# Taps and low parts on VectorE, queries by rows, layer-norm sums by VectorE: one change to a decoder step on eight Trainium2 cores

### Which function is being tuned?

```python
proj = x @ w_in                       # glu | q,k,v | gate | beta, decay | branch gates
u = glu_a * sigmoid(glu_b);  cv = silu(layer_norm(causal_dwconv(u, width 31)));  br_a = cv @ w_conv_out
q, k, v = split(silu(causal_dwconv(qkv, w_short)))          # width 4
q, k = l2_norm(q) * DK**-0.5, l2_norm(k)
o, s = gated_delta_rule(q, k, v, beta, logdecay, s0)         # chunks of 64 tokens, WY form
br_b = (rms_norm(o) * silu(gate)) @ w_dn_out
h = layer_norm(ALPHA * x + (sigmoid(g_a) * br_a + sigmoid(g_b) * br_b) @ w_o)     # ln1
h = layer_norm(ALPHA * h + attention(h @ w_xq, mem_k, mem_v) @ w_xo)             # ln2, 4 heads, 256 memory tokens
y = layer_norm(ALPHA * h + relu(h @ w_ff1)**2 @ w_ff2)                           # ln3
```

### What was edited?

- `copy_out` on ScalarE ends after the three copies into `raw`; `add_taps` on VectorE makes the fourth tap by two `tensor_scalar`.
- VectorE makes the low parts of all eight windows; the memory's chunks 8 to 12 stay with GpSimd.
- silu of a value window is one slice later; `kt` 0 to 3 one slice earlier, `kt` 4 as far behind it as before, one slice more between it and `kf`; one slice more before `xt`, so each slice from there to `mv1` stands one place later; the conv norm's last steps are moved behind two more slices.
- Buffers join the ring one by one: at slots 18, 19, 27, 28, each with its own wait.
- `wt`: each 64x128 product is made as two 64x64 ones.
- `lnst`: VectorE adds the eight blocks of h and squares (four at a time); PE then has 2 products, not 8.
- The queries are one item `xq` by rows; ScalarE copies the rows, PE turns them (`xqt`), VectorE puts the norm in. `sc` 0 to 2 stand together behind it. The second `turn` is one slice later.

```diff
-    + [("mv2", 4), ("xq0", 4), ("xq1", 4), ("mv3", 4), ("xo0", 4), ("xo1", 4), ("ff1", 8)] \
+    + [("mv2", 4), ("xq", 8), ("mv3", 4), ("xo0", 4), ("xo1", 4), ("ff1", 8)] \
...
+JOINS = {FIRST_SLOT["gb"] + 2: 5, FIRST_SLOT["gb"] + 3: 4, FIRST_SLOT["branch_delta"]: 6, FIRST_SLOT["branch_delta"] + 1: 7}
...
-LOW_ON_VECTOR = [0, 1, 4] + list(range(len(WINDOWS) + 5, DENSE + SLOTS - FF_SLOT0))
+LOW_ON_VECTOR = list(range(len(WINDOWS))) + list(range(len(WINDOWS) + 5, DENSE + SLOTS - FF_SLOT0))
...
-PLAN = [("bd", 0, 2), 7, ("bdT", 0, 1), 4, ("bdS", 0, 1), 5, 8, ("kt", 0, 4), 2, ("kt", 4, 5), 2, ("kf", 0, 3), 2, ("kf", 3, 5),
+PLAN = [("bd", 0, 2), 7, ("bdT", 0, 1), 4, ("bdS", 0, 1), 5, 7, ("kt", 0, 4), 2, ("kt", 4, 5), 3, ("kf", 0, 3), 2, ("kf", 3, 5),
...
-        ("kts", 4, 5), 1, ("abc", 13, 15), 2,
+        ("kts", 4, 5), 1, ("abc", 13, 15), 3,
...
-PLAN += [("cvr", 0, 1), ("on", 0, 1), 1, ("cvn", 0, 1), 1, ("cvs", 0, 1), 1, ("cvz", 0, 1), 1, ("onz", 0, 1)]
+PLAN += [("cvr", 0, 1), ("on", 0, 1), 1, ("cvn", 0, 1), 1, ("cvs", 0, 1), 3, ("cvz", 0, 1), ("onz", 0, 1)]
...
-PLAN += [upto("xq0") - 2, ("lnst", 0, 1)]
-PLAN += [upto("xq0") + 2, ("sc", 0, 1)]
-PLAN += [upto("xq1") + 2, ("sc", 1, GROUPS), ("pt", 0, 1), 1, ("pt", 1, GROUPS), 1, ("av", 0, GROUPS), ("aot", 0, GROUPS)]
-PLAN += [upto("ff1") - 6, ("lnst", 1, 2), 7, ("turn", 0, 2)]
+PLAN += [upto("xq") - 6, ("lnst", 0, 1)]
+PLAN += [upto("xq") + 1, ("xqt", 0, 2), 2, ("sc", 0, GROUPS), ("pt", 0, 1), 1, ("pt", 1, GROUPS), ("av", 0, GROUPS), ("aot", 0, GROUPS)]
+PLAN += [upto("ff1") - 6, ("lnst", 1, 2), 8, ("turn", 0, 2)]
...
+    JOIN_WAITS = {4: (("wt", TILES),), 5: (("vt", TILES),), 6: (("ku", CHUNKS), ("sku", 1)), 7: (("u_new", CHUNKS), ("su_new", 1))}
...
-                    for c in range(2):
-                        ins = product(outs[c][:, a:a + CHUNK], kth[half_rows(c), t, h], yinv[half_rows(c), t, h])
+                    for half in range(2):
+                        dims = half_rows(half)
+                        for c in range(2):
+                            ins = product(outs[c][dims, a:a + CHUNK], kth[half_rows(c), t, h, dims], yinv[half_rows(c), t, h])
...
-            for kb in range(KB):
-                ins = product(out[:, 0:2 * TOK], ones_ln, hs[:, kb].rearrange("p s t -> p (s t)"), kb == 0, kb == KB - 1)
+            for half in range(2):
+                ins = product(out[:, 0:2 * TOK], ones_ln, lnp[:, half], half == 0, half == 1)
...
-            A_(dst[:, 0:SPAN], lo[:, 0:SPAN], ACT.Copy, scale=w)
-            A_(dst[:, SPAN:2 * SPAN], hi[:, 0:SPAN], ACT.Copy, scale=w).then_inc(taken[ITEM[name] % 2], 1)
...
+            own.step(V.tensor_copy(r[:, QH + SEQ:2 * QH + SEQ], qhist[:, c]))
+            own.step(V.tensor_scalar(dst[:, 0:SEQ], r[:, QH:QH + SEQ], w, None, mul))
+            own(V.tensor_scalar(dst[:, SEQ:2 * SPAN], r[:, 2 * QH + SEQ:], w, None, mul))
...
+        def ln_sums(n, half):
+
+            dve.wait_ge(S("h_sq"), 2 * n + half + 1)
+            four = hs[:, 4 * half:4 * half + 4].rearrange("p k s t -> p (s t) k")
+            V.tensor_reduce(lnp[:, half], four, X, add).then_inc(S("ln_sums"), 1)
...
+        def xqt_(i):
+
+            if i == 0:
+                return
+            dve.wait_ge(S("gwb"), 1)
+            for half in range(2):
+                blocks = slice(4 * half, 4 * half + 4)
+                a = xqt[:, blocks, 0:TOK]
+                own(TT(a, bc(gwb[:, blocks, 0], TOK), over(lnb[:, 0], 4), mul))
+                rows = bank("xqt", 0).rearrange("p (j b t) -> p b j t", j=4, b=2)[:, half]
+                own.step(TT(a[:, :, 0:OWN], a[:, :, 0:OWN], rows, sub))
+                rows = bank("xqt", 1)[:, 0:2 * P].rearrange("p (j b t) -> p b j t", j=2, b=4)[:, 2 * half:2 * half + 2, :, 0:DEC_SEQ]
+                dst = a[:, :, OWN:TOK].rearrange("p (b j) t -> p b j t", b=2)
+                own(TT(dst, dst, rows, sub))
+                own(TT(a, a, over(lnb[:, 2], 4), mul))
+                STT(a, bc(gwb[:, blocks, 1], TOK), X_DIM ** -0.5, a, mul, add).then_inc(S("xqt_taken"), 1)
```

More of the change, by code:

```diff
@@ L83, in slots_of @@
         return 1
-    return 4 if name in ("ga", "gb", "wo", "ff1") or name[:3] in ("ffr", "ff2") else 2
+    return 4 if name in ("ga", "gb", "wo", "xq", "ff1") or name[:3] in ("ffr", "ff2") else 2
 FF_ORDER = ["ff1", "ffr1", "ff2_0", "ffr2", "ff2_1", "ffr3", "ff2_2", "ff2_3"]
@@ L94 @@
 SLOTS = int(_slots)
-GROWN = FIRST_SLOT["mv0"]
-GROWN_ORDER = list(range(RING, RING + MORE)) + [(GROWN + i) % RING for i in range(RING)]
-BUFFER = [s % RING if s < GROWN else GROWN_ORDER[(s - GROWN) % len(GROWN_ORDER)] for s in range(SLOTS)]
+JOINS = {FIRST_SLOT["gb"] + 2: 5, FIRST_SLOT["gb"] + 3: 4, FIRST_SLOT["branch_delta"]: 6, FIRST_SLOT["branch_delta"] + 1: 7}
+assert len(JOINS) == MORE
+_queue = list(range(RING))
+BUFFER = []
+for _s in range(SLOTS):
+    BUFFER.append(JOINS[_s] if _s in JOINS else _queue.pop(0))
+    _queue.append(BUFFER[-1])
 LOADS = [BUFFER[1:s + 1].count(BUFFER[s]) for s in range(SLOTS)]
@@ L1674, in turned, with scale_columns, f @@
             return f
[L1676 to L1680, removed]
+        def scale_columns(stage, at0):
+            def f(i):
+                if i:
+                    act.wait_ge(S(stage), 2)
+                    src = bank(stage, 1)[:, 0:2 * P].rearrange("p (j b t) -> p b j t", j=2, b=4)[:, :, :, DEC_SEQ:DEC_SEQ + 2]
+                    A_(gwb[:, at0:at0 + KB].rearrange("p (b j) t -> p b j t", b=4), src, ACT.Copy).then_inc(S("gwb"), 1)
+            return f
         def hidt(i):
@@ L1793, in wot @@
                     times_scale(0, half)
+                for half in range(2):
+                    ln_sums(0, half)
         def residual(name):
@@ L1801, in residual @@
             times_scale(1, half)
-        def normed(name, dst, scale):
-            j = norm_block(name)
-            dve.wait_ge(S("gwb"), j // 4 + 1)
-            for i in range(4):
-                ins = STT(dst[:, i], lnb[:, 0], gwb[:, j + i, 0:1], blocks_of(name, 0, TOK)[:, i], mul, sub)
-            ins.then_inc(taken[ITEM[name] % 2], 1)
-            dve.wait_ge(*emptied(name))
-            own(TT(dst, dst, over(lnb[:, 2], 4), mul))
-            return STT(dst, bc(gwb[:, j:j + 4, 1], TOK), scale, dst, mul, add)
+            ln_sums(1, half)
         def evacuate(name):
@@ L2063, in cvs @@
             mean, root = cst4[:, 0], cst4[:, 2]
-            dve.wait_ge(S("cv_root"), 1)
+            dve.wait_ge(S("root"), 1)
             own(V.reciprocal(root, root))
@@ L2122, in yst @@
             dve.wait_ge(S("y_sq"), 2)
-            V.tensor_scalar(var, stat[:, 1, 1:2], part, 0.0, add, ALU.max).then_inc(S("ln_var"), 1)
+            V.tensor_scalar(var, stat[:, 1, 1:2], part, 0.0, add, ALU.max).then_inc(S("variance"), 1)
             own.step(STT(second, ff2_rows[:, HALVES[1]], mean, g3[:, HALVES[1]], sub, mul))
-            dve.wait_ge(S("ln_root"), 3)
+            dve.wait_ge(S("root"), 4)
             own(V.reciprocal(inv, var))
@@ L2148, in _ @@
                 "sku": lambda c: new_state("sku", 0, LAST, ss, "sstate_new"), "ku": lambda c: new_state("ku", c, c // 2, sp, "state_new"),
-                "onz": delta_normed, "cvn": cvn, "cvs": cvs, "wot": wot, "turn": turn, "lnst": lnst, "hidt": hidt, "ff2": ff2, "yst": yst,
+                "onz": delta_normed, "cvn": cvn, "cvs": cvs, "wot": wot, "xqt": xqt_, "turn": turn, "lnst": lnst, "hidt": hidt, "ff2": ff2, "yst": yst,
                 "sc": sc, "av": av}, filler())
```

61 lines of the change are left out of this document (26 added, 35 removed).

### Where does the old version spend its time?

How to read it: one execution, slowest core, us unless ns; L and a number is a source line. 1 busy time by engine, 2 the same in 40 slices (tenths; PEclk the granted TensorE clock), 3 DMA queues, 4 the chain that set the end, 5 groups by cost and what they waited for, 6 DMA issues and landing times.

```text
span 402.1 us, 7975 instructions; the slowest of 8 cores (399.4 to 402.1 us)
## 1 busy us (share of the span) xinstructions
PE 384.7 (96%) x3212; PEld 301.9 (75%) x3212; DVE 222.1 (55%) x399; ACT 205.9 (51%) x362; POOL 111.1 (28%) x125
## 2 busy tenths in 40 slices
PE   8999979999998899999999999999999999999992
PEld 3699969999955587569997456997784677676771
DVE  1558985546754514333381504153118899898954
ACT  2539689738593464102662113242127697776731
POOL 3022420008799999964200100050000000000000
PEclk9999987999999999999999999999999999999998
DMA  7983330495765303460399999995688999999961
GB/s 173 311 261 104 105 106 2 108 309 185 240 222 198 106 3 104 147 234 41 117 278 328 333 342 340 336 342 208 205 277 289 303 325 341 330 337 331 342 106 29
DMA packets 18084, 88.43 MB, mean 220 GB/s; under 512 B 4416, under 2 KB 6720, under 8 KB 8064
## 3 DMA queue, kind: packets, MB, share of 16 engines
q1 hardware_dynamic: 18048, 87.92, 67.6%
HBM read 86.67 MB, written 1.24 MB: 219 GB/s over the span
## 4 chain that ended last, share of the span: by engine, by line
PE 86%; DVE 6%; ACT 3%; DMA 2%; issue 1%; SPq 0%; DVEq 0%; ACTq 0%
PE bank L788 41%; PE bank L927 14%; PE bank L743 13%; PE bank L751 9%; PE bank L757 5%; DMA x<-xT 2%; ACT a_in L1565 1%; PE bank L816 1%; DVE inverse_t L1985 1%; ACT values_by_token L1616 1%; DVE ring_lo L1741 1%; DVE values L1767 1%; PE bank L968 1%; PE bank L1311 0%; PE bank L1223 0%
## 5 line engine op out<-in xcount | busy, mean ns | idle before, releaser
L1741 DVE TENSOR_TENSOR ring_lo<-ring,ff_hi 128x2048 fp32r<-128x2048 f32 x28 | 63.7, 2289 | 9.4 <-ACT ff_hi L1435 9.1
L1435 ACT ACTIVATE ff_hi<-ring 128x2048 fp32r<-128x2048 f32 x28 | 53.3, 1914 | 11.2 <-PE bank L788 8.2
L1435 ACT ACTIVATE w_hi<-ring 128x1024 fp32r<-128x1024 f32 x24 | 24.9, 1055 | 51.7 <-PE bank L788 24.6
L788 PE MATMUL bank<-x_hi,w_hi 128*128 128x260 f32 x128 | 38.3, 299 | 0.0
L627 POOL TENSOR_TENSOR ring_lo<-ring,w_hi 128x1024 fp32r<-128x1024 f32 x10 | 23.8, 2382 | 50.7 <-ACT w_hi L1435 50.7
L788 PE MATMUL bank<-x_lo,w_hi 128*128 128x260 f32 x128 | 37.2, 290 | 0.0
L788 PE MATMUL bank<-x_hi,ring_lo 128*128 128x260 f32 x128 | 37.1, 290 | 0.0
L620 POOL TENSOR_TENSOR conv_out<-conv_out,conv_tap 128x408 f32<-128x408 f32 x30 | 31.8, 1059 | 2.4
L1741 DVE TENSOR_TENSOR ring_lo<-ring,w_hi 128x1024 fp32r<-128x1024 f32 x14 | 16.9, 1223 | 25.7 <-ACT w_hi L1435 25.4
L743 PE MATMUL bank<-x_own,ring 128*128 128x96 f32 (+1 forms) x256 | 30.4, 276 | 0.0
L743 PEld LDWEIGHTS bank<-x_own,ring 128*128 128x128 f32 x256 | 29.5, 192 | 0.2
(11 more groups left out here) (339 smaller groups left out, 861.7 us busy)
## 6 DMA issues: line engine op xcount, KB each, us to landing
ring<-w SPq DMA_DIRECT2D x75, 1024.0 KB, 9.1
x<-xT SPq DMA_DIRECT2D x4, 544.0 KB, 10.2
ring<-w SPq DMA_DIRECT2D x2, 512.0 KB, 8.2
mem<-memT SPq DMA_DIRECT2D x1, 1024.0 KB, 10.5
cache_k<-kT SPq DMA_DIRECT2D x1, 1024.0 KB, 23.8
cache_v<-v SPq DMA_DIRECT2D x1, 1024.0 KB, 25.7
consts<-cst SPq DMA_DIRECT2D x1, 412.0 KB, 8.6
g<-g SPq DMA_DIRECT2D x1, 288.0 KB
```

The lines of the kernel that those rows point to most:

```text
L788: ins = T.matmul(out, lhsT=a, rhs=b, start=(start and i == 0), stop=(stop and i == 2))
L1435: A_(high, w, ACT.Copy).then_inc(S("w_hi"), 1)
L1741: TT(low, w, high.bitcast(f32), sub).then_inc(low_made(n)[0], 1)
```

### What were the times without the change?

| | us |
|---|---|
| median of 3 runs (403.01 to 403.19) | 403.11 |
| the profiled execution, device time | 403.85 |
| its slowest core (core 2), first to last instruction | 402.1 |
| its fastest core (core 4) | 399.4 |

### What did the forecast say?

PE, busy 384.7 of 402.1 us, was taken as the bound; terms summed to -6.75, taking core 1 from 400.5 to 393.75, 395.5 with 1.75 around the span, taken as 395.2; range 392.0 to 399.3.

### Did it help?

The edit saved 1.2% of the run time.

| | us |
|---|---|
| before, median of 5 runs (403.01 to 403.42) | 403.19 |
| after, median of 5 runs (398.13 to 399.68) | 398.96 |
| ratio, with its 95% interval | 0.9884 (0.9854 to 0.9915) |
| predicted (range 392.0 to 399.3) | 395.2 |
| the profiled execution after: device time, span of its slowest core | 398.56, 396.8 |

The account below looks back on a forecast made before the run.

Parts of the forecast that it names:

- Windows: Value windows: new tap 0.4, small copies 0.2 each; VectorE's 5.3 us a window fits PE's 5.76.
- The `kt` stall: PE's 2.89 us stand at `kt` 4 goes, a new one of about 0.7 comes at `kf` 3: gain 2.2.
- `xt`, recurrence: One more slice covers the waits at `xt` (-0.9); the new state makes `ws` late in four steps (+1.2).
- The slice moved past the recurrence: Sample's slice comes between `ku` and next `ws`; PE waits for VectorE's new state: +1.2, ends 0.6 and 1.8.
- The clock: Other cores lose their dip; no fall expected behind the short `kf` 3 stand; if one comes, 1.6 is lost.
- `wt` cut in two: At `wt`, 128 half-size records in 2.8 us for 3.7 before; -0.7, as `uv` still waits for ScalarE's copy.
- Conv norm and joins: Moved `cvz` and `onz` and earlier ring joins: nothing; conv norm bounded by one low part, 1.23, either way.
- Queries and norms: Queries by rows -1.7, including a +0.5 wait at `sc` 1; first layer norm's sums -1.5, second's -0.95.
- The second: Rival: VectorE takes back part, terms at bad ends or a clock that still falls: 397 to 399; chance 0.20.
- The first: Rival: new stands stay covered; state, `kf` 3 and hidden rows arrive in time: 392.1; chance 0.15.
- the third: Rival: weights set the pace behind 200 us, so query and norm gains come to nothing: 399.3; chance 0.07.
- the fourth: Rival: slower; the new tap in the windows costs 2.25, not 0.4, and VectorE decides: 405.0; chance 0.03.

Follow-up runs that it names:

- the pair of edits: Changed kernel with bank of `qn` free at the root: 399.53 us; separately, changed kernel with ScalarE's exit of `ga` behind `gb`'s first slice: 398.41 us.
- the run with both: Changed kernel with the bank of `qn` free at the root and the exit of `ga` behind `gb`'s first slice: 397.21 us.
- two kernels: Changed kernel with the bank of `qn` free at the root, without and with the exit of `ga` behind `gb`'s first slice: 399.53 and 397.21 us.
- a third kernel: Changed kernel without the one more slice before `xt`, and all four buffers joining the ring at slot `mv0`: 394.92 us.
- one run in which I expected the pause: Changed kernel without the one more slice before `xt`, and the bank of `qn` free at the root: 393.98 us.

### Why was the prediction right, and where it was wrong?

- *Windows.* Right: the new tap took 0.48 (taken: 0.4), the small copies 0.16, and PE waits for no low part there. That this hung on GpSimd's being idle was argued then and is shown by the run with its low parts back (+3.1).
- *The `kt` stall.* Right in place and size: 0.47 at `kf` 3 for 0.7, and no fall there; the old order puts 2.27 and the fall back.
- *`xt`, recurrence.* Right: -1.1 and +1.4 for -0.9 and +1.2, at the state, as said.
- *The slice moved past the recurrence.* Here is the step that failed. Under "The slice moved past the recurrence" I priced the moved slices only between `ku` and `ws`, PE's records against VectorE's new state. A moved slice takes along what ScalarE issues at the end of its item, and I counted none of it: the exit of `ga` (4.0 us) passed the copies of `w_t`, that of `mk0` the conv norm's rows. I also did not ask which chain the slice in front of `wt` had covered: `qn`, the root, VectorE's 1.95 and 1.16. The earlier trace rows show the place before with only 0.34 of stand, and I took it to stay so, without a reason. It came to +0.5 at `wt`, where I had -0.7, and to 0.66 at the conv norm, where I had nothing; undoing the shift brings 4.5 us in all, with the clock.
- *The clock.* I wrote that the other cores lose their dip. They lost that of the `kt` stall, and four of the eight got one at `wt`: 1.9 on the slowest core. "It is short enough that I expect no fall" was asked of `kf` 3 only, not of the new stand that I did not see.
- *`wt` cut in two.* By records 1.0 rather than 0.7 (4.04 against 5.02) in the kernel without the shift, with the stands of 0.47 and 0.22 in it. By the Trainium skill, TensorEngine Tiling (Array Packing), section Instruction Overhead, the prediction's estimate was 0.5, at 25 ns a record; the rows give twice that, as 118 records in a row took 17 ns each.
- *Conv norm and joins.* For the joins the price of nothing was right, as far as 394.92 beside 394.49 can tell. The conv norm's move cost 0.25 by itself, within the bounds that I gave, and seems to save more beside the shift.
- *Queries and norms.* Right within 0.4, the second norm with the part that it gives back (0.5 for 0.7). The stand of 0.38 at `sc` 1 is the 0.5 of the prediction: its record names no releaser, but VectorE's last step on the second half of the queries ends at 268.75 and PE goes on at 268.85.
- *Rivals.* The second gives the measured time by number (397 to 399), but only a part of its mechanism: a clock did fall, if at another place, while its stands at `kf` 3, the state, `sc` and the second norm were near the forecast's, not at their bad ends. The loss came through ScalarE's queue and the chain of the queries. The first is refuted by the stands, the third by the even pitch of `xq` (2.87 for two slices) and by gains behind 200 us that came as priced, the fourth by the tap of 0.48.

### What carries over to other kernels?

When a slice of filler is moved, list for each engine what it issues at that slice and at the end of its item, and look for each such step at what it now stands ahead of; here PE's own records were the smaller part of the price. Where two queues hold the same place, removing either showed little here (399.5 and 398.4 for 399.0); only the pair of edits and the run with both tell. And price a new stand twice: once for its length, once for a clock that falls behind it on some cores, since the slowest core sets the time.

### What did the runs show of the hardware that I had not expected?

- PE stood where nothing that the profile shows held it, perhaps for its instructions. It ran the 64x64 records at 1.99 / 118 = 0.017 us each and then stood, without a releaser, 0.63 to 1.21 us on all eight cores in two kernels, always after record 118, and in a third kernel on three cores after 133, about as many later as there were records fewer ahead. A load of 16 KB of instructions ran some 0.25 us after the run of records had begun (shown on core 3 above); by the view its transfer was over well before PE stopped, so what PE waited for is not shown. The Trainium skill, Runtime: NRT & Kernel Launch, section Instruction fetch mechanics, says that the sequencer streams such blocks itself and that crossing into the next is mostly hidden; with a record every 17 ns it may not have been. That the supply of instructions is the cause is not shown: no run moved the place of the load by itself, and one run in which I expected the pause did not have it.
- Whether the clock falls does not follow from the longest stand alone. In the profiled executions it fell at `wt` behind stands of 1.68 and 0.50 on four cores of eight, behind 1.68 and 0.22 on two, behind 0.66 to 1.21 on three, with `wt` in whole products and no stand over 0.48 on two, and with 0.47, 0.22 and 0.47 on none. What sets this was not settled.
